# Issuing the down weights of the middle expert sets from ScalarE's queue

### What is the reference?

```python
combine = jnp.sum(jax.nn.one_hot(gidx, N_EXPERTS, dtype=jnp.float32) * wts[..., None], axis=1)
a = jnp.einsum('td,edf->tef', t, w_gate)      # 32 experts, 1024 x 256 each
u = jnp.einsum('td,edf->tef', t, w_up)
hh = jax.nn.silu(a) * u * combine[:, :, None].astype(t.dtype)
y = jnp.einsum('tef,efd->td', hh, w_down)     # 32 experts, 256 x 1024 each
```

### What does the change do?

The loads of slots 4 and 5 for sets 1 to 6 leave SP's list. ACT issues them on its own queue instead: after it has evicted both halves of the down product of set g, it issues both down pieces of set g+1, for g from 0 to 5. Set 0 and the last set are loaded by SP as before. ACT's loop over the sets is split so that set 6 stands by itself.

```diff
@@ SP, one_set
+                        if s >= WAYS and not first and not last:
+                            continue
                         if first and s >= WAYS:
                             sp.wait_ge(half_ps, at(half_ps, l))
...
                         elif last:
                             sp.wait_ge(gu_ps, at(gu_ps, l, 4 * g + (LAST_D_SLOT[s - 4] - 3)))
-                        elif s == 4:
-                            sp.wait_ge(down_half, at(down_half, l, g))
-                        else:
-                            sp.wait_ge(down_ps, at(down_ps, l, g))
@@ ACT, one_set
                         copy(yg[:, half * 512:(half + 1) * 512], ps[:, 4 + half, :]).then_inc(yg_sb, 1)
-                loop_sets(act, one_set)
+                    if not last and not (isinstance(g, int) and g == NG - 2):
+                        for s in (4, 5):
+                            i = g * PER_SET + (l * PER_LAYER + NT + PER_SET + s)
+                            act.dma_start(slot(s), a["stream"][bass.ds(i, 1)].rearrange("b p n -> p (b n)")).then_inc(slot_in[s], 16)
+                one_set(0, True, False)
+                with act.Fori(1, NG - 2) as g:
+                    one_set(g, False, False)
+                one_set(NG - 2, False, False)
+                one_set(NG - 1, False, True)
```

### Where does the old version spend its time?

The page is one execution under the profiler, slowest core; times in us unless marked ns, Lnnn a source line. Parts: engine busy times, 40 slices in busy tenths (PEclk is TensorE's granted clock), DMA queues, the critical chain, the costliest instruction groups (busy, mean ns, idle before and its releaser), DMA issues.

```text
span 1043.8 us, 13749 instructions
## 1 busy us (share of the span) xinstructions
PE 883.5 (85%) x5652; PEld 623.7 (60%) x5652; DVE 393.1 (38%) x642; ACT 282.9 (27%) x454; POOL 339.2 (32%) x100
## 2 busy tenths in 40 slices
PE   5999889998879877778669997999978788877785
PEld 4998769997744423333259986899976533312231
DVE  3078744129451211111350987422392521111113
ACT  3343445543311000000223444255323010000001
POOL 3888133686500000000147862357863000000000
PEclk9999979999979999999979999899999899999998
DMA  9754122356659999999965640224657699999994
GB/s 365 294 183 169 64 81 81 138 198 240 251 227 414 413 412 417 417 416 417 409 253 175 229 161 1 81 82 162 263 223 284 240 413 418 415 410 417 416 414 172
DMA packets 49013, 282.78 MB, mean 271 GB/s; under 512 B 2352, under 2 KB 2608, under 8 KB 40512
## 3 DMA queue, kind: packets, MB, share of 16 engines
q1 hardware_dynamic: 48208, 277.79, 67.2%
q0 software_dynamic: 752, 4.23, 1.1%
HBM read 280.96 MB, written 1.05 MB: 270 GB/s over the span
## 4 chain that ended last, share of the span: by engine, by line
PE 43%; issue 21%; DMA 15%; DVE 12%; ACT 4%; POOL 3%; SPq 0%; DVEq 0%; POOLq 0%; ACTq 0%
PE ps L606 41%; DMA ring<-in_stream 15%; POOL w_lo L561 3%; DVE xn L1656 2%; ACT w_hi L1103 2%; DVE gates L1526 1%; DVE mix_lo L1662 1%; PE ps L926 1%; DVE gates L1524 1%; DVE gates L1545 1%; ACT xn L1223 1%; DVE gates L1543 1%; DVE gates L1650 0%; DVE xn L1475 0%; DVE st L1541 0%
## 5 line engine op out<-in xcount | busy, mean ns | idle before, releaser
L561 POOL TENSOR_TENSOR w_lo<-ring,w_hi 128x2048 fp32r<-128x2048 f32 (+1 forms) x71 | 321.3, 4528 | 207.6 <-ACT w_hi L1103 205.9
L1103 ACT ACTIVATE w_hi<-ring 128x2048 fp32r<-128x2048 f32 (+1 forms) x71 | 132.3, 1865 | 118.3 <-PE ps L606 114.8
L606 PE MATMUL ps<-ring,gates 128*32 128x512 f32 x928 | 115.4, 597 | 36.5 <-DMA ring<-in_stream 36.5
L606 PE MATMUL ps<-hT_hi,w_hi 128*128 128x256 f32 x512 | 131.4, 293 | 0.0
L1701 DVE TENSOR_TENSOR x<-x,ps 128x512 f32<-128x512 f32 x64 | 43.9, 688 | 228.1 <-PE ps L606 227.9
L606 PE MATMUL ps<-hT_lo,w_hi 128*128 128x256 f32 x512 | 128.7, 288 | 0.0
L606 PE MATMUL ps<-ring,zkv 128*32 128x512 f32 x512 | 99.3, 603 | 18.3 <-DMA ring<-in_stream 10.9
L606 PEld LDWEIGHTS ps<-hT_hi,w_hi 128*128 128x128 f32 x512 | 100.7, 197 | 1.7 <-issue 1.6
L606 PEld LDWEIGHTS ps<-hT_lo,w_hi 128*128 128x128 f32 x512 | 100.8, 197 | 0.6 <-issue 0.5
L606 PEld LDWEIGHTS ps<-ring,gates 128*32 128x32 f32 x928 | 26.5, 109 | 106.0 <-issue 76.7
L1276 ACT ACTIVATE keysT<-ps 128x256 f32<-128x256 f32 x16 | 6.1, 384 | 258.4 <-PE ps L606 258.4
(11 more groups left out here) (229 smaller groups left out, 1351.4 us busy)
## 6 DMA issues: line engine op xcount, KB each, us to landing
ring<-in_stream SPq DMA_DIRECT2D x118, 2048.0 KB, 19.5
extra<-in_stream SPq DMA_DIRECT2D x6, 2048.0 KB, 9.0
ring<-in_stream SPq DMA_DIRECT2D x8, 1024.0 KB, 15.6
ring<-in_stream SPq DMA_DIRECT2D x4, 1552.0 KB, 20.4
wup<-in_up POOLq DMA_DIRECT2D x2, 1280.0 KB, 11.8
x<-in_x SPq DMA_DIRECT2D x1, 1024.0 KB, 4.9
cbias<-in_rel POOLq DMA_DIRECT2D x2, 512.0 KB, 16.5
out_dram<-gates SPq DMA_DIRECT2D x2, 512.0 KB, 2.7
```

The source lines that it names most:

```text
L561: pool.tensor_tensor(part_of(w_lo, n), raw_half(n), part_of(w_hi, n).bitcast(F32), ALU.subtract).then_inc(lo_made, 1)
L606: return pe.matmul(out, lhsT, rhs, start=start, stop=stop)
L1103: return act.activation(out, in_, ACT.Copy, scale=scale)
```

### How long did it take before?

| | us |
|---|---|
| median of 3 runs | 1047.64 |
| lowest to highest | 1039.0 to 1047.72 |
| the profiled execution's own time | 1045.92 |
| its span in the profile | 1043.8 |
| PE busy | 883.5 (85%) |
| DVE busy | 393.1 (38%) |
| ACT busy | 282.9 (27%) |
| data moved | 282.78 MB, mean 271 GB/s |
| chain of waits | PE 43%, issue 21%, DMA 15%, DVE 12%, ACT 4%, POOL 3% |

### Faster or slower?

Change in run time: +1.4%.

| | before | changed |
|---|---|---|
| median of 4 runs, us | 1047.18 | 1061.49 |
| lowest to highest, us | 1039.0 to 1047.72 | 1053.75 to 1065.07 |
| ratio, 95% interval | | 1.0139 [1.0074, 1.0205] |
| the profiled execution's own time, us | 1045.92 | 1053.75 |
| its span, us | 1043.8 | 1051.9 |

The kernel became slower. The runs of the kernel before lie in two groups, at 1035 to 1041 us and at 1045 to 1049 us, so that a ratio taken over the runs differs from the ratio of the two medians.

The account below looks back on a forecast made before the run. The prediction took transfers to bound the middle expert sets and a serial PE and ACT chain to follow at each layer's end. About 9 us per layer, 18 us over two layers, gave 1047.6 + 18 = 1066 us, range 1046 to 1080.

Parts of the forecast that it names:

- The transfers bound the middle sets, and no byte is removed: Middle expert sets: transfers at share 1.02 and 416 GB/s, PE busy 22.82 of 30 us; the change removes no byte or matmul.
- The later issue alone is hidden: Down pieces issued after ACT's eviction of the set ahead, 471.2 for set 6: hidden, as four gate/up pieces are still queued.
- Two queues share the engines, and the down pieces take bandwidth from the gate/up pieces: Beside the ring's stream, 1.28 MB of wup landed in 12.7 us, some 100 of 416 GB/s; down pieces would take bandwidth likewise.
- In the steady middle this costs nothing: Steady middle sets: later gate/up pieces cost nothing, since transfers stay busy and PE has 7 us of slack per set.
- The last gate/up piece lands up to 10.2 us later, and each layer ends about 9 us later, 18 us in all: Set 6, layer's end: last gate/up piece up to two pieces late; 10.2 less 1.41 us of waiting in the serial PE/ACT chain.

### Why was the prediction right, and where a term was off?

The forecast was 1066 us with a range of 1046 to 1080, against 1061.49 measured, 1047.18 before.

The main cause: the down pieces of each set of four experts, once moved to the queue of ACT (ScalarE), share the DMA engines with the gate/up pieces of their own set, which PE (TensorE) needs first, instead of queueing behind them on the queue of SP (SyncE). A fourth gate/up piece starts 9.3 us late in the next-to-last middle set and 6.4 us late in the last one, at an unchanged 416 GB/s in the middle, and each layer's end pays for it. Shown by placement: with ACT issuing the down pieces of sets 1 to 4 only, the kernel took 1047.04 us (ratio 1.0015 [0.996, 1.007]); with sets 5 and 6 only, 1067.76 (1.0253 [1.0171, 1.0335]). Shown by order: with ACT's loads held back until the set's fourth gate/up piece had landed, 1053.49 (1.0068 [1.0045, 1.0091]).

- The transfers bound the middle sets, and no byte is removed: right. In the middle the engines' share stayed at 1.02 with 416 GB/s.
- The later issue alone is hidden: right as far as it was tried. With SP issuing the two pieces up to 3.6 us later, after ACT's eviction, but in the old queue, the kernel took 1047.3 us (ratio 1.0015 [0.9969, 1.0061]).
- Two queues share the engines, and the down pieces take bandwidth from the gate/up pieces: right in kind, and too small in the row it was read from. That row, a 1.28 MB load of POOL's queue, gave a second queue some 100 of 416 GB/s; ACT's queue moved 2.62 MB in 9 us, 291 GB/s. From 450 to 459 us ACT's queue had 68.8% and SP's 35.6% of the engines. The Trainium skill (DMA: Bandwidth & Descriptors, section Queues, rings and completion order) says that each DMA engine takes turns between the queues it has work for, a packet of several descriptors at a time. The traces fit the taking of turns, and a turn that is larger when the runs are: with the down pieces in runs of 4 KB instead of 16 KB the shares were 48.0% and 55.0%.
- In the steady middle this costs nothing: right, by the kernel with sets 1 to 4 on ACT. From SP's first load of set 1 to the last down product of layer 1 it took 203.43 us, and from that load to the store of the output in layer 2 213.61 us, against 203.45 and 213.67. This held although in layer 1 PE's waits were bunched (nine of up to 6.4 us instead of 19 of up to 1.7) and its granted clock fell from 1.00 to 0.89 to 0.94, part of the matmuls running at 1.2 instead of 2.4 GHz; PE had the room.
- The last gate/up piece lands up to 10.2 us later, and each layer ends about 9 us later, 18 us in all: this term was mis-sized. In the traced execution layer 1 lost 6.3 us and layer 2 4.7 us (9.2 in a second traced one). A delay of 9.3 us was there, but in set 5. The step took set 6 as if its down pieces went out at the old moment, 471.2 us, with all four gate/up pieces still to come. By then every set had slipped: set 5 was done 10.7 us late, the pair went out at 481.05 us, when only the fourth gate/up piece and 0.8 us of the third had still to land, and the fourth started 6.4 us late. With sets 5 and 6 alone on ACT there is less such slip: set 6's fourth piece was 9.7 us late, layer 1's experts took 213.64 us (10.2 more than before), and the whole kernel lost 20.5 us by the medians: the forecast's sum fits that kernel better than the one it was made for.
- The 10.2 us of that term were partly luck. At the 100 GB/s that it had read, three or four outstanding gate/up pieces come 5 to 6 us later (an estimate, from 2.1 MB a piece and 316 instead of 416 GB/s). The two whole pieces were taken as the bound, and the larger share of ACT's queue brought set 5's delay near it.
- A part that the forecast did not have: between the layers 2.8 us came back in both traces of the change (307.87 against 310.64 us). 1.9 us of that is visible: the first conversion of layer 2's weights no longer waits for its load, 0.73 us behind the issue of `wup`, a load of layer 2 that goes out when layer 1's last down product is done, instead of 2.63. Other variants had 308.4 to 312.2 us there, so the rest is not told from variation.

The lower clock does not carry the loss. In layer 2 the trace with the larger loss (9.2 against 4.7 us) is the one whose set 5 ran at the full clock: its 26 first down products took 4.09 us instead of 6.45. PE was earlier there, ACT's last pair went out at 994.67 instead of 1000.08 us, and it overtook two gate/up pieces instead of one; PE waited 7.79 us for the third. Behind that wait the lower clock added up to 2.2 us (7.79 instead of 5.62 us to the next piece). No run holds the clock fixed, so its share is bounded here and not measured.

What stays open: the medians lie 14.3 us apart (11.8 when run again), the spans of the two traced executions lie 8.1 and 12.8 us above that of the kernel before. The difference between the two traces is layer 2's varying loss; what sets PE's place there apart from one execution to the next was not found. Runs of the kernel before spread from 1035.36 to 1048.89 us. The traced run of the kernel with sets 1 to 4 on ACT reached the experts' first load at 300.11 instead of 311.65 us, ahead of all that was changed; why it does so was not tried. All eight runs of the change (1053.75 us and more) lie above all 31 of the kernel before.

### What carries over to other kernels?

When loads saturate the DMA engines, one queue in the order of use is a schedule: a second queue gave no bandwidth here, it took away the order. Before moving loads to another issuer, ask which piece the consumer needs next and what the moved load will now run beside. The lateness cost nothing in the saturated middle, as long as the last two sets kept the old order, and it was paid when those two had it. So look at the stage's end first, and test it by changing only the last iterations.

### What did the runs show of the hardware?

- Share by run length: ACT's queue with 16 KB runs and SP's with 4 KB runs had 68.8% and 35.6% of the engines; with 4 KB runs on both, 48.0% and 55.0%.
- With 4 KB runs in all of the ring's loads the engines moved 410 GB/s from 325 to 480 us; with 16 KB runs in the down pieces, a third of the bytes, 415.
- ACT's issue of a 2 MB load took 0.34 us when its own queue was empty, while SP's, behind four or five outstanding loads, took up to 9.6 us in the kernel before. That relief gained nothing here.
- The Trainium skill (DMA: Bandwidth & Descriptors, section Issuing engines are not separate DMA queues) says that loads from several engines interleave on the same DMA engines, and that issuing from several saves only issue time. The traces agree on the bandwidth, 416 GB/s with one queue and with two; they add that the interleaving cost 1.4% here.
- TensorE's clock fell where its waits were bunched, at equal sums: with 24.3 us of waits in 19 pieces it was granted 1.00 of full speed, with 24.5 us in six pieces 0.83 to 0.94 in the same stage. Where only sets 1 to 4 had it (0.89 to 0.94) and the transfers were the bound, it cost nothing.
